# One inference step of a small decoder: the V projection's sample tile with high and low parts side by side, and the small products between V and U moved into V's last column block

## The chip, the cores and the metric

The kernel runs on one core of a Trainium2 chip. The metric is the device time of one execution in microseconds (us). Five engines run side by side, each with a queue of its own that is worked off in order: TensorE (PE; its weight loads are PEld), VectorE (DVE), ScalarE (ACT), GpSimd (POOL) and SyncE (SP), the last of which here only issues DMAs. They wait for each other by semaphores: counters that one engine raises and another waits on.

## What is computed

The reference is one step of a two-layer decoder over 256 prompt tokens and 64 sample tokens (8 sequences of 8). The change lies in the first layer's mixer, which is, cut to what matters:

```python
def chunk_gmlp(x, norm_g, w_in, b_in, sgu_g, w_s, b_s, w_out, b_out):
    h = rmsnorm(x, norm_g)
    z = jax.nn.gelu(h @ w_in + b_in)             # 1024 -> 4096
    u, v = z[..., :2048], z[..., 2048:]
    v = rmsnorm(v, sgu_g)
    # 8 channel groups, chunks of 128 positions (the sample's have 8)
    w = w_s[:, :L, :L] * tril
    mix = einsum('gij,bnjgc->bnigc', w, vg) + b_s
    return (u * mix) @ w_out + b_out, v
```

A dense SwiGLU, a latent attention over a paged cache and an eight-expert SwiGLU layer follow; the diff does not touch them.

## The kernel before

The 320 tokens stand in three tiles: two of 128 prompt rows (t = 0, 1) and one of 64 sample rows (t = 2). Matrix products keep nearly full precision by splitting each operand into a high part (rounded to fp32r) and a low part (the rest): `products` (L1546 and after) issues three matmuls, high x high, high x low and low x high, on lines 1550, 1551 and 1552. `hTp` holds the two parts of the normed input, transposed; its gain is in it, while the row's factor RSTD is applied to the results.

**Weight units.** Weights come in units of 1 MB ([128, 2048] floats), numbered in the order of use: units 0 to 7 are V (two halves h of the 1024 input channels for each of four column blocks n), 8 to 15 are U, 16 to 23 the output projection, and so on. Each passes through three engines: SP loads it into one of six raw slots (L450), ScalarE copies its high part into one of four high slots (`dense_high`, L597 to L603), VectorE subtracts and leaves the low part in the raw slot (`dense_low`, L965 to L969). TensorE raises `unit_used` once for each unit that it has finished; this is the release on which SP loads the unit six later and ScalarE copies the unit four later. TensorE waits for a unit's split in `dense_unit`. On ScalarE and VectorE the copies and splits stand in one queue with their other work: `ahead(i)` puts all of them up to unit i at that place. There is no planner; the order is the program's.

**V.** For each column block n of 512 columns TensorE goes through half 0 and then half 1; in each half through the tiles 0, 1, 2, with 12 matmuls to a tile (4 blocks of 128 channels by three products), all six blocks of one n adding up in three PSUM banks. A tile of a column block has the index o = 3n + t and the bank o mod 8. VectorE then writes `V = bank * RSTD + bias` (L1060, one instruction for each o, "the bias"), ScalarE applies GELU to it (L632). On both engines `ahead(2n + 4)` stands in front of the work on t = 0 of block n: the bias of o = 6 stands behind the split of unit 8, that of o = 9 behind the split of unit 10.

**Between V and U.** When the twelve biases are issued, VectorE multiplies the mixing weights by the mask (L1061). TensorE waits for that (`ws_done`) and for the eighth bias, and issues the small products: two into bank 7 (L1613) that replicate an 8 x 8 corner of the weights for the sample rows, and a spread of RSTD over all rows into bank 6 (`spread_rms`, L1542). VectorE copies both out (L1063, L1064) and builds the sample's mixing weights in eight products (L1066).

**U and after.** U is computed transposed: 16 column blocks c of 128, two to a unit, 24 matmuls of 320 columns each. The third block waits for the copies above. Meanwhile ScalarE squares V (L637) and VectorE norms it, tile by tile, with one unit's split between the first and second tile (L1074 is the norm's last instruction). Only then does VectorE scale the U blocks (L1081), in order, with `ahead(D_U + c // 2 + 3)` in front of each; ScalarE applies GELU to each (L643) and copies the next unit. 48 mixing products follow on TensorE (L1638, L1639; the first eight blocks need U's scaled banks free, the last eight the gating's), the gating on VectorE (L1095, L1096), and the output projection, which starts on the whole gating.

**POOL's queue** opens with the load of the page table, and then waits for the normed V, which it stores.

Of the kernel before, what the change touches and what calls it, by code (L numbers as in the profile page):

```python
# [42 lines left out]
def yoco_step(nc, xp, xs_in, c_lat, c_kr, ptab, consts, cols, b_v, sgu_g, w_in, wsT, b_s, w_out,  # L43
# [6 lines left out]
    with ctx:  # L50
# [22 lines left out]
        def area(kb, *shape, r=False):  # L73


            n = 1
            for s in shape:
                n *= s
            assert int(kb * 256) + n <= ARENA and kb * 32 == int(kb * 32)
            name = f"at{kb}_{n}" + ("_r" if r else "")  # L80
            if name not in placed:
                placed[name] = nc.alloc_sbuf_tensor_at(name.replace(".", "_"), [P, n], f32r if r else f32,
                                                       offset=slab_at + int(kb * 1024))
            v = placed[name][:, :]
            if len(shape) == 2:
                return v.rearrange("p (a b) -> p a b", a=shape[0])
            if len(shape) == 3:
                return v.rearrange("p (a b c) -> p a b c", a=shape[0], b=shape[1])
            if len(shape) == 4:
                return v.rearrange("p (a b c d) -> p a b c d", a=shape[0], b=shape[1], c=shape[2])  # L90
            return v
# [22 lines left out]
        Rbc = area(70.5, NTOK)  # L114
        um = area(102.5, 2, NTOK)
        hTp = (area(82.5, KC, NTOK, r=True), area(72.5, KC, NTOK, r=True))
        u_high = [area(k, 8, NTOK, r=True) for k in (44, 82.5)]
        u_low = area(24, 16, NTOK, r=True)

# [106 lines left out]
        x_new, sq_done, stats_mm, rms_ready, scaled = (sem(n) for n in (  # L226
            "residual_columns", "column_squares", "statistics_mm", "rms_ready", "rms_scaled"))

        nsq, nxs, ntr, nht, n_hi, n_lo = (sem(n) for n in (
            "norm_squares", "norm_scaled", "norm_transposed", "norm_evacuated", "norm_high", "norm_split"))  # L230
        ug_hi, ug_lo, ff_hi, ff_lo = (sem(n) for n in ("gated_high", "gated_split", "ff_high", "ff_split"))
# [277 lines left out]
        @block.gpsimd  # L509
        def _(pool):  # L510
            pool.dma_start(pages_i[:, :], ptab).then_inc(s_pt, 16)
            pool.wait_ge(v_norm, 3)
            pool.dma_start(v_s, V[0:NSMP, 2, :]).then_inc(v_out, 16)
            pool.memset(blank, 0.0).then_inc(s_zero, 1)
# [423 lines left out]
        def _(dve):  # L938
# [110 lines left out]
            for o in range(12):  # L1049
                n, t = o // NT, o % NT  # L1050
                R, c = slice(0, ROWS[t]), slice(n * 512, (n + 1) * 512)
                if t == 0:
                    ahead(2 * n + 4)
                if o == 0:
                    dve.wait_ge(s_gm, 16 * 5)
                if t == NT - 1:
                    dve.wait_ge(unit_used, 2 * n + 2)
                else:
                    dve.wait_ge(v_mm, 2 * n + t + 1)
                STT(V[R, t, c], bank[o % 8][R, :], st[R, RSTD + t:RSTD + t + 1], bv_bc[R, c], MUL, ADD).then_inc(v_biased, 1)  # L1060
            TT(ws[:, :, :], ws[:, :, :], triu.unsqueeze(1).to_broadcast([P, N_GROUPS, P]), MUL).then_inc(ws_done, 1)  # L1061
            dve.wait_ge(stats_mm, 1)
            CP(Rbc, bank[6][:, 0:NTOK])  # L1063
            link(CP(wrep[0:64, :, :], bank[7][0:64, 0:64].rearrange("p (g i) -> p g i", g=8)))  # L1064
            for g in range(N_GROUPS):
                i = TT(ws_new[0:64, g, :, :], wrep[0:64, g, :].unsqueeze(1).to_broadcast([64, 8, 8]),  # L1066
                       K[0:64, C_BLK:C_BLK + 64].rearrange("p (b i) -> p b i", b=8), MUL)
            i.then_inc(ws_done, 1)
            for t in range(NT):
                R = slice(0, ROWS[t])  # L1070
                ahead(D_U + min(t + 2, 3))
# [455 lines left out]
        def _(pe):  # L1527
# [61 lines left out]
                    if t == NT - 1:  # L1589
                        i.then_inc(ntr, 1)  # L1590
            for n in range(4):
                for h in range(2):
                    w = dense_unit(2 * n + h, 4, first=n == 0 and h == 0)
                    for t in range(NT):
                        o = NT * n + t
                        if o >= 8 and h == 0:
                            pe.wait_ge(v_biased, o - 7)
                        elif h == 0:
                            pe.wait_ge(n_lo, min(8, o + 1))
                            pe.wait_ge(x_new, o + 1)  # L1600
                        elif n == 0:
                            pe.wait_ge(n_lo, 8)
                        for k in range(4):
                            if o == 0 and h == 0:
                                pe.wait_ge(n_lo, k + 1)
                            i = products(bank[o % 8][0:ROWS[t], :], [x[:, 4 * h + k, tok(t)] for x in hTp],
                                         [x[:, k, :] for x in w], h == 0 and k == 0, h == 1 and k == 3)
                        if h and t < NT - 1:
                            i.then_inc(v_mm, 1)
                    i.then_inc(unit_used, 1)  # L1610
            pe.wait_ge(ws_done, 1)
            pe.wait_ge(v_biased, 8)
            mm(bank[7][0:64, 0:64], K[0:8, C_REP:C_REP + 64], ws[0:8, :, 0:8], start=True, stop=True)  # L1613
            spread_rms(bank[6], RSTD)
            for c in range(16):
                o = 12 + c
                if c % 2 == 0:
# [495 lines left out]
```

## Time and profile before

| | us |
|---|---|
| three runs | 1761.36, 1763.22, 1758.72 |
| their median | 1761.36 |
| the profiled execution | 1757.85 |
| its span (first to last instruction) | 1756.1 |
| TensorE busy in it | 1666.9 (95%) |
| VectorE busy | 1232.3 (70%) |
| ScalarE busy | 950.4 (54%) |

The profiled execution is one run of the program. Times of rows are counted from its span's start. A row of instructions in order of time has its start, its duration, engine, line, operation, what is written and read, the shape, how many were merged into the row, and in brackets how long the engine was idle before it and what it waited for. Matmuls are pipelined: their durations overlap, and the pace is read from one start to the next. Granted clock (PEclk) is the share of TensorE's 2.4 GHz; 0.50 is 1.2 GHz.

### The profile page before, as it was taken

The numbers are of one execution on the slowest core, as the hardware profiler recorded it, in microseconds if no ns is written. First come the engines' busy times: TensorE is split into PE (matmuls) and PEld (weight loads), VectorE is DVE, ScalarE is ACT, GpSimd is POOL, SyncE is SP. The second block draws the span as 40 slices with busy tenths as digits, with TensorE's granted clock in tenths as the row PEclk, the third lists the DMA queues.
The fourth block names the chain that finished last, engine by engine and source line by source line (L and its number), as shares of the span: only waits on it lengthen the run. The fifth ranks groups of instructions, "written<-read, shape, count | busy, mean of one in ns | idle before, by whom it ended". The sixth has DMA issues, their size and how long they took to land.

```text
span 1756.1 us, 24189 instructions
## 1 busy us (share of the span) xinstructions
PE 1666.9 (95%) x8674; PEld 1398.7 (80%) x8674; DVE 1232.3 (70%) x1578; ACT 950.4 (54%) x1178; POOL 95.6 (5%) x160
## 2 busy tenths in 40 slices
PE   7999999999988899999998999999999999999993
PEld 5798999999866767777776688888888888888882
DVE  5467455553567575565636888888898888888883
ACT  5344343432434454444422577777777777777771
POOL 0000000000001102221100200000000000000001
PEclk9999999999989999999998999999999999999997
DMA  8472434443331101111115699999999999999993
GB/s 323 136 284 90 160 127 145 152 140 122 114 145 39 31 0 40 44 37 30 30 49 228 268 388 390 378 377 381 369 391 360 400 363 392 367 386 382 374 357 103
DMA packets 77244, 390.39 MB, mean 222 GB/s; under 512 B 8768, under 2 KB 19280, under 8 KB 40112
## 3 DMA queue, kind: packets, MB, share of 16 engines
q1 hardware_dynamic: 65264, 355.49, 53.1%
q0 software_dynamic: 9024, 25.06, 4.4%
q10 hardware_dynamic: 2880, 8.83, 1.3%
q8 instruction: 48, 0.79, 0.2%
q14 instruction: 28, 0.23, 0.0%
HBM read 371.90 MB, written 17.45 MB: 222 GB/s over the span
## 4 chain that ended last, share of the span: by engine, by line
issue 45%; PE 40%; DVE 10%; ACT 2%; DMA 1%; POOL 1%; DVEq 0%; SPq 0%; POOLq 0%; ACTq 0%; PEldq 0%
PE bank L1550 11%; PE bank L1552 11%; PE bank L1551 11%; PE bank L1826 2%; DVE sks L1279 1%; ACT at L806 1%; PE bank L1746 1%; POOL expert_inputs L559 1%; DVE rs_t L958 1%; DVE rs_t L959 1%; DVE st L1333 1%; DMA at<-in_w_in 0%; PE bank L1961 0%; PE bank L1879 0%; PE bank L1771 0%
## 5 line engine op out<-in xcount | busy, mean ns | idle before, releaser
L1550 PE MATMUL bank<-at_r,at_r 128*128 128x512 f32 (+3 forms) x2076 | 756.0, 364 | 12.6 <-DVE at_r L1193 2.4
L1552 PE MATMUL bank<-at_r,at_r 128*128 128x512 f32 (+3 forms) x2076 | 746.5, 360 | 0.0
L1551 PE MATMUL bank<-at_r,at_r 128*128 128x512 f32 (+3 forms) x2076 | 745.6, 359 | 0.0
L1358 DVE TENSOR_TENSOR at_r<-at,at_r 128x2048 fp32r<-128x2048 f32 x264 | 597.0, 2289 | 80.7 <-ACT at_r L846 75.8
L846 ACT ACTIVATE at_r<-at 128x2048 fp32r<-128x2048 f32 x264 | 495.9, 1911 | 1.1 <-PE bank L1552 1.1
L1550 PEld LDWEIGHTS bank<-at_r,at_r 128*128 128x128 f32 (+1 forms) x2076 | 386.4, 186 | 67.0 <-DVE at_r L1358 4.6
L1552 PEld LDWEIGHTS bank<-at_r,at_r 128*128 128x128 f32 (+1 forms) x2076 | 386.2, 186 | 54.5
L1551 PEld LDWEIGHTS bank<-at_r,at_r 128*128 128x128 f32 (+1 forms) x2076 | 386.8, 186 | 50.3
L969 DVE TENSOR_TENSOR at_r<-at,at_r 128x2048 fp32r<-128x2048 f32 x56 | 128.0, 2288 | 99.7 <-ACT at_r L603 99.6
L603 ACT ACTIVATE at_r<-at 128x2048 fp32r<-128x2048 f32 x57 | 109.0, 1913 | 129.8 <-PE bank L1552 120.1
L1279 DVE TENSOR_REDUCE sks<-at 128x8 f32<-128x1024 f32 x64 | 77.8, 1216 | 79.0 <-ACT at L806 79.0
L806 ACT ACTIVATE at<-bank 128x512 f32<-128x512 f32 x128 | 69.4, 594 | 94.4 <-PE bank L1552 83.7
L1550 PE MATMUL bank<-at_r 128*128 128x512 f32 x256 | 105.5, 412 | 7.7 <-DVE at_r L1268 7.7
L883 ACT ACTIVATE at_r<-bank 128x256 fp32r<-128x256 f32 x88 | 33.8, 384 | 133.0 <-PE bank L1980 132.9
L1552 PE MATMUL bank<-at_r 128*128 128x512 f32 x256 | 100.4, 392 | 0.0
L1551 PE MATMUL bank<-at_r 128*128 128x512 f32 x256 | 100.1, 391 | 0.0
L895 ACT ACTIVATE at<-bank 128x256 f32<-128x256 f32 x88 | 33.8, 385 | 63.7 <-PE bank L1552 63.7
L1550 PEld LDWEIGHTS bank<-at_r 128*128 128x128 f32 x256 | 48.1, 188 | 20.3 <-DVE at_r L1268 11.1
L1552 PEld LDWEIGHTS bank<-at_r 128*128 128x128 f32 x256 | 48.1, 188 | 10.7
L1551 PEld LDWEIGHTS bank<-at_r 128*128 128x128 f32 x256 | 48.3, 189 | 8.1
L532 POOL DMA_DIRECT2D at<-in_c_lat x64 | 34.4, 538 | 303.1 <-issue 303.1
L1121 DVE TENSOR_TENSOR at<-bank,at 128x320 f32<-128x320 f32 x22 | 10.8, 490 | 54.3 <-PE bank L1552 54.2
(311 smaller groups left out, 1303.6 us busy)
## 6 DMA issues: line engine op xcount, KB each, us to landing
at<-in_m_un SPq DMA_DIRECT2D x264, 1024.0 KB, 4.9
at<-in_d_gu SPq DMA_DIRECT2D x22, 1024.0 KB, 4.8
at<-in_w_in SPq DMA_DIRECT2D x16, 1024.0 KB, 6.6
at<-in_d_down SPq DMA_DIRECT2D x11, 1024.0 KB, 4.9
at<-in_w_out SPq DMA_DIRECT2D x8, 1024.0 KB, 6.7
at<-in_c_lat POOLq DMA_DIRECT2D x64, 128.0 KB, 2.3
expert_inputs<-at POOLq DMA_DIRECT2D x2, 3072.0 KB, 21.9
at<-in_w_o SPq DMA_DIRECT2D x2, 2048.0 KB, 10.4
```

Of the source, the lines that this page charges most:

```text
L532: pool.dma_start(Cpg[par][:, p, :], c_lat[bass.ds(page, 1)].rearrange("a p r -> (a p) r"))\
L603: A(dense_high_part[h], raw[i], ACT.Copy).then_inc(u_hi, 1)
L806: i = A(sjunk[:, 4 * hf:4 * hf + 4, :], bank[2 * (p % 2) + hf].rearrange("p (h d) -> p h d", h=4), ACT.Square)
L846: A(high_part[hi_slot[q]], raw[raw_slot[q]], ACT.Copy).then_inc(u_hi, 1)
L883: A(hmT[0][:, j % 2, :, :], bank[4 + j % 2][:, 0:2 * P].rearrange("p (k s) -> p k s", k=2), ACT.Copy).then_inc(e_trd, 1)
L969: TT(low_part[i], raw[i], dense_high_part[h].bitcast(f32), SUB).then_inc(u_lo, 1)
L1279: RED(sks[:, p, :], sjunk, AX, ADD).then_inc(kk_red, 1)
L1358: TT(low_part[raw_slot[q]], raw[raw_slot[q]], high_part[hi_slot[q]].bitcast(f32), SUB).then_inc(u_lo, 1)
L1550: mm(out, xh, wh, start=first, stop=False)
L1551: mm(out, xh, wl, start=False, stop=False)
L1552: return mm(out, xl, wh, start=False, stop=last)
L1826: mm(o, Cpg[par][:, p, r * P:(r + 1) * P], PT[:, p, :], start=(p == 0), stop=False)
```

## The change

hS, of the size [128, 8, 128], holds for each of the 8 channel blocks the 64 sample columns of the high part and, side by side with them, the 64 of the low part. POOL fills it with two copies, in front of its wait for the normed V, when the eighth low column is there. A sample block then takes two matmuls per channel block instead of three: hS against the high weights and hS against the low weights. Rows 0 to 63 of its bank hold what the high part gives, rows 64 to 127 what the low part gives (with low x low now among it). VectorE's bias of a sample tile becomes two instructions, the second waiting for the first: the low rows with the bias added, then the high rows with that result added.

TensorE's order in a column block becomes (h, t) = (0,0), (0,1), (1,0), (1,1), (0,2), (1,2); the units are released after (0,2) and (1,2). The small products stand in front of the last column block, with their two waits. VectorE's mask product stands behind the bias of o = 5, and its copies and the eight products of the sample's mixing weights behind the bias of o = 9.

```diff
+        hS = area(24, KC, 2 * NSMP, r=True)
...
         def _(pool):
             pool.dma_start(pages_i[:, :], ptab).then_inc(s_pt, 16)
+            pool.wait_ge(n_lo, 8)
+            for part in range(2):
+                nc.gpsimd.tensor_copy(hS[:, :, part * NSMP:(part + 1) * NSMP],
+                                      hTp[part][:, :, 2 * P:NTOK].bitcast(f32)).then_inc(hs_done, 1)
             pool.wait_ge(v_norm, 3)
...
-                STT(V[R, t, c], bank[o % 8][R, :], st[R, RSTD + t:RSTD + t + 1], bv_bc[R, c], MUL, ADD).then_inc(v_biased, 1)
-            TT(ws[:, :, :], ws[:, :, :], triu.unsqueeze(1).to_broadcast([P, N_GROUPS, P]), MUL).then_inc(ws_done, 1)
-            dve.wait_ge(stats_mm, 1)
-            CP(Rbc, bank[6][:, 0:NTOK])
...
+                add, rs = bv_bc[R, c], st[R, RSTD + t:RSTD + t + 1]
+                if t == NT - 1:
+                    link(STT(V[R, t, c], bank[o % 8][NSMP:2 * NSMP, :], rs, add, MUL, ADD))
+                    add = V[R, t, c]
+                STT(V[R, t, c], bank[o % 8][R, :], rs, add, MUL, ADD).then_inc(v_biased, 1)
+                if o == 5:
+                    TT(ws[:, :, :], ws[:, :, :], triu.unsqueeze(1).to_broadcast([P, N_GROUPS, P]), MUL).then_inc(ws_done, 1)
+                if o == 9:
+                    dve.wait_ge(stats_mm, 1)
+                    CP(Rbc, bank[6][:, 0:NTOK])
+                    link(CP(wrep[0:64, :, :], bank[7][0:64, 0:64].rearrange("p (g i) -> p g i", g=8)))
+                    for g in range(N_GROUPS):
...
             for n in range(4):
-                for h in range(2):
-                    w = dense_unit(2 * n + h, 4, first=n == 0 and h == 0)
-                    for t in range(NT):
...
-                    i.then_inc(unit_used, 1)
-            pe.wait_ge(ws_done, 1)
-            pe.wait_ge(v_biased, 8)
-            mm(bank[7][0:64, 0:64], K[0:8, C_REP:C_REP + 64], ws[0:8, :, 0:8], start=True, stop=True)
-            spread_rms(bank[6], RSTD)
+                if n == 3:
+                    pe.wait_ge(ws_done, 1)
+                    pe.wait_ge(v_biased, 8)
+                    mm(bank[7][0:64, 0:64], K[0:8, C_REP:C_REP + 64], ws[0:8, :, 0:8], start=True, stop=True)
+                    spread_rms(bank[6], RSTD)
+                for h, t in ((0, 0), (0, 1), (1, 0), (1, 1), (0, 2), (1, 2)):
+                    if t != 1:
+                        w = dense_unit(2 * n + h, 4, first=n == 0 and h == 0)
...
+                    if n == 0 and t == NT - 1:
+                        pe.wait_ge(hs_done, 2)
+                    for k in range(4):
...
+                        if t < NT - 1:
+                            i = products(bank[o % 8][:, :], [x[:, 4 * h + k, tok(t)] for x in hTp],
+                                         [x[:, k, :] for x in w], first, last)
+                        else:
+                            mm(bank[o % 8][:, :], hS[:, 4 * h + k, :], w[0][:, k, :], start=first, stop=False)
+                            i = mm(bank[o % 8][:, :], hS[:, 4 * h + k, :], w[1][:, k, :], start=False, stop=last)
+                    if t == NT - 1:
+                        i.then_inc(unit_used, 1)
+                    elif h:
+                        i.then_inc(v_mm, 1)
```

## Rows read from the trace of the kernel before

**Rows 1.** The page: its first line, and SP's loads of w_in.
```profile
span 1756.1 us, 24189 instructions
...
at<-in_w_in SPq DMA_DIRECT2D x16, 1024.0 KB, 6.6
```

**Rows 2.** PE in order of time: unit 2's first product, its sample block, unit 3's first.
```profile
32.68 0.39 PE L1550 MATMUL bank<-at_r,at_r 128*128 128x512 f32 x1
...
38.12 0.40 PE L1550 MATMUL bank<-at_r,at_r 128*64 128x512 f32 x1
...
40.88 0.39 PE L1550 MATMUL bank<-at_r,at_r 128*128 128x512 f32 x1
```

**Rows 3.** Order of time: splits of units 1 to 3, first sample product, POOL's fill.
```profile
20.75 2.28 DVE L969 TENSOR_TENSOR at_r<-at,at_r 128x2048 fp32r<-128x2048 f32 x1
...
26.95 4.49 DVE L969 TENSOR_TENSOR at_r<-at,at_r 128x2048 fp32r<-128x2048 f32 x2
...
21.72 0.40 PE L1550 MATMUL bank<-at_r,at_r 128*64 128x512 f32 x1
...
103.43 0.54 POOL L514 MEMSET at<- 128x512 f32 x1
```

**Rows 4.** Order of time: unit 5's first product (unit 4 released), split of unit 8, bias.
```profile
57.28 0.39 PE L1550 MATMUL bank<-at_r,at_r 128*128 128x512 f32 x1
...
59.49 2.29 DVE L969 TENSOR_TENSOR at_r<-at,at_r 128x2048 fp32r<-128x2048 f32 x1 [4.67 <-ACT at_r L603]
61.70 0.75 DVE L1060 SCALAR_TENSOR_TENSOR at<-bank,st,at 128x512 f32<-128x512 f32 x1
```

**Rows 5.** Order of time, V to U: DVE's last bias, PE's small products and U's first.
```profile
82.09 0.74 DVE L1060 SCALAR_TENSOR_TENSOR at<-bank,st,at 64x512 f32<-64x512 f32 x1 [2.01 <-PE bank L1552]
82.75 1.21 DVE L1061 TENSOR_TENSOR at<-at,K 128x1024 f32<-128x1024 f32 x1
85.38 0.49 DVE L1063 COPY at<-bank 128x320 f32<-128x320 f32 x1 [1.42 <-PE bank L1542]
...
87.12 0.14 DVE L955 TENSOR_SCALAR rs_m<-st 128x1 f32<-128x1 f32 x1
...
84.02 0.33 PE L1613 MATMUL bank<-at,K 8*64 8x64 f32 x2 [1.97 <-DVE at L1061]
...
85.27 0.42 PE L1550 MATMUL bank<-at_r,at_r 128*128 128x320 f32 x1
```

**Rows 6.** Order of time: first square, unit 11's copy, U's loop, mixing, gating, output projection.
```profile
83.53 1.91 ACT L637 ACTIVATE at<-at 128x2048 f32<-128x2048 f32 x1
...
89.63 1.91 ACT L603 ACTIVATE at_r<-at 128x2048 fp32r<-128x2048 f32 x1
...
102.46 0.87 DVE L1081 TENSOR_TENSOR at<-bank,at 128x320 f32<-128x320 f32 x2
105.82 2.29 DVE L969 TENSOR_TENSOR at_r<-at,at_r 128x2048 fp32r<-128x2048 f32 x1 [2.49 <-ACT at_r L603]
...
143.96 0.49 DVE L1095 TENSOR_TENSOR at<-bank,at 128x320 f32<-128x320 f32 x1
...
141.69 0.61 PE L1638 MATMUL bank<-at,at 128*128 128x128 f32 x4
...
157.28 0.43 PE L1639 MATMUL bank<-at,at 64*128 64x64 f32 x2
159.38 0.38 PE L1550 MATMUL bank<-at_r,at_r 128*128 128x320 f32 x1 [1.67 <-DVE at L1096]
```

**Rows 7.** Windows: length, busy us (count) PE, PEld, DVE, ACT, POOL; PEclk; DMA; GB/s.
```profile
85.30:88.00 2.70, 2.70 (x19) 2.70 (x19) 2.45 (x15) 2.52 (x5) 0.00 (x0) 1.00 0.61 211
...
160.00:210.00 50.00, 50.00 (x343) 50.00 (x342) 21.26 (x21) 12.52 (x7) 0.00 (x0) 1.00 0.37 128
...
223.00:225.30 2.30, 0.50 (x4) 0.24 (x2) 2.18 (x3) 2.28 (x2) 0.00 (x0) 1.00 0.46 57
...
226.50:229.90 3.40, 3.40 (x15) 3.40 (x14) 1.86 (x12) 0.00 (x0) 0.00 (x0) 0.50 0.35 149
```

More of the change, by code:

```diff
@@ L227, in yoco_step @@
             "residual_columns", "column_squares", "statistics_mm", "rms_ready", "rms_scaled"))
+        hs_done = sem("sample_columns_side_by_side")
         nsq, nxs, ntr, nht, n_hi, n_lo = (sem(n) for n in (
@@ L1059, in _ @@
                     dve.wait_ge(v_mm, 2 * n + t + 1)
-                STT(V[R, t, c], bank[o % 8][R, :], st[R, RSTD + t:RSTD + t + 1], bv_bc[R, c], MUL, ADD).then_inc(v_biased, 1)
-            TT(ws[:, :, :], ws[:, :, :], triu.unsqueeze(1).to_broadcast([P, N_GROUPS, P]), MUL).then_inc(ws_done, 1)
-            dve.wait_ge(stats_mm, 1)
-            CP(Rbc, bank[6][:, 0:NTOK])
[L1064 to L1068, printed above, removed]
+                add, rs = bv_bc[R, c], st[R, RSTD + t:RSTD + t + 1]
[10 more added lines that the diff above has]
+                    for g in range(N_GROUPS):
+                        i = TT(ws_new[0:64, g, :, :], wrep[0:64, g, :].unsqueeze(1).to_broadcast([64, 8, 8]),
+                               K[0:64, C_BLK:C_BLK + 64].rearrange("p (b i) -> p b i", b=8), MUL)
+                    i.then_inc(ws_done, 1)
             for t in range(NT):
@@ L1591, in _ @@
             for n in range(4):
-                for h in range(2):
-                    w = dense_unit(2 * n + h, 4, first=n == 0 and h == 0)
-                    for t in range(NT):
[L1595 to L1609, printed above, removed]
-                    i.then_inc(unit_used, 1)
@@ L1611, in _ @@
-            pe.wait_ge(ws_done, 1)
-            pe.wait_ge(v_biased, 8)
-            mm(bank[7][0:64, 0:64], K[0:8, C_REP:C_REP + 64], ws[0:8, :, 0:8], start=True, stop=True)
-            spread_rms(bank[6], RSTD)
+                if n == 3:
[6 more added lines that the diff above has]
+                        w = dense_unit(2 * n + h, 4, first=n == 0 and h == 0)
+                    o = NT * n + t
+                    if o >= 8 and h == 0:
+                        pe.wait_ge(v_biased, o - 7)
+                    elif h == 0:
+                        pe.wait_ge(n_lo, min(8, o + 1))
+                        pe.wait_ge(x_new, o + 1)
+                    elif n == 0:
+                        pe.wait_ge(n_lo, 8)
+                    if n == 0 and t == NT - 1:
+                        pe.wait_ge(hs_done, 2)
+                    for k in range(4):
+                        if o == 0 and h == 0:
+                            pe.wait_ge(n_lo, k + 1)
+                        first, last = h == 0 and k == 0, h == 1 and k == 3
+                        if t < NT - 1:
[8 more added lines that the diff above has]
+                        i.then_inc(v_mm, 1)
```

## The prediction

> **What bounds the kernel now.** I read the page first, then the windows of the first 240 us, then the instructions in order of time, engine by engine. The page has one number I need: the span, 1756.1 us [rows 1]. Everything the diff touches lies in the first 142 us; what follows starts when the output projection starts, at 159.38 [rows 6], and only its start can move it.
>
> In the V stage TensorE's products stand back to back: 24 of them, of 512 columns each, take 38.12 - 32.68 = 5.44 us and a sample block of 12 takes 40.88 - 38.12 = 2.76 [rows 2]. So a product costs 0.227 us whether its stationary has 128 or 64 columns.
>
> Behind V the binding engine changes. The last bias of V ends at 82.09 + 0.74 = 82.83 [rows 5]. From there ScalarE's GELU and three squares, VectorE's norm, then a closed loop of ScalarE and VectorE run on: each U unit's split waits 2.49 us for ScalarE's copy [rows 6], never for a product. The gating begins at 143.96, and TensorE, idle 1.67 us, starts the output projection on its last instruction (L1096) [rows 6]. TensorE had finished U at 141.69 [rows 6]. So the end follows the last bias of V, and not the products of V or U.
>
> **The change part by part.**
>
> *Products.* Sample blocks fall from 12 products to 8 and keep the 512 moving columns: 8 x 0.227 = 1.81 us for 2.76. A round of V (two units, six blocks) takes 64 x 0.227 = 14.51 us for 16.40. Four rounds save 7.6 us of TensorE.
>
> *First round.* Unit 1 is now wanted after 24 products instead of 36, at 21.72 [rows 3]. Its low part is being made from 20.75 to 23.03 [rows 3]. TensorE waits until about 23.1, 1.4 us. Two blocks later, at 28.54, it wants the side-by-side columns hS.
>
> *The two POOL copies.* No copy on POOL is in the trace; the nearest row is its 128x512 fill, 0.54 us [rows 3]. The copies can start when the eighth low column is there, near 20.9, so they have 7.6 us, seven times the fills' price. The cost is 0 from below, since before 28.54 nothing waits for them; from above, if each takes 4.49 us (VectorE's splits of two units, eight times the elements [rows 3]), 20.9 + 9.0 = 29.9 and 1.3 us are lost. I take 0, by the fill. POOL's own queue behind them waits for the V norm and loses nothing.
> The Trainium skill ("GPSIMD Engine Reference", 2.1 Instruction dispatch) says that the first call to a freshly loaded GpSimd kernel pays a code load of about 6 us. As an estimate from that page this would put the copies' end near 28, hardly late, and a stall up to 2 us if they begin only at 23; no row here shows such a load. The same notes ("SBUF — State Buffer", two separate sides) make a VectorE instruction with two SBUF inputs and a GpSimd instruction that reads SBUF exclude each other, whoever starts first. VectorE's split of unit 1 is such an instruction and starts the moment that the copies are released; by that rule the copies begin at 23.03 behind it, still in time, or, if POOL wins, unit 1 is late by one copy.
>
> From 28.54, two sample blocks end the round at 32.17. Units 2 and 3 are split by 26.95 + 4.49 = 31.44 [rows 3], in time. Round 1 ends at 46.68, round 2 at 61.19; within round 2 the fifth unit release comes 1.81 earlier, at 59.38.
>
> *A wait that the new order makes, ahead of round 3.* The small products (the ws replication and the RSTD spread) now stand before round 3 and wait for the eighth bias. VectorE runs that bias behind the splits of units 7 and 8, and ScalarE's copy of unit 8 waits for the fifth release. Before, that release came in mid-round; now it comes one sample block before the round's end. The chain's steps, from the same steps in before [rows 4]: the split starts 59.49 - 57.28 = 2.21 after the release (ScalarE's copy lies between), the seventh bias 61.70 - 59.49 = 2.21 behind that, the eighth 0.66 later (82.75 - 82.09 [rows 5]) and lasting 0.74. So 59.38 + 2.21 + 2.21 + 0.66 + 0.74 = 65.20, and TensorE goes on near 65.26: a stall of 4.1 us. Behind it stand the whole of round 3 and U.
>
> *Round 3.* Small products 85.27 - 84.02 = 1.25 us [rows 5], to 66.51; round 3 to 81.02, seventh release at 79.21. Before, the small products and their 1.97 us of waiting lay behind V [rows 5]; U now starts at 81.02 instead of 85.27, 4.25 us earlier.
>
> *The last bias.* The tenth bias stands behind the split of unit 10, whose copy waits for the seventh release: 79.21 + 2.21 + 2.21 = 83.63. Before, that release came one round behind the fifth, 57.28 + 16.40 = 73.68, 8 us ahead of V's end. Then, as moved by the diff, the copies of the spread RSTD and of the replica, and the eight products of the mixing weights: 0.66 to 84.29, and 87.12 - 85.38 = 1.74 [rows 5] to 86.03. The eleventh bias takes 0.66; the sample's is now two instructions, the second waiting for the first: 86.69 to 87.43, then to 88.2. The last bias ends at 88.2 instead of 82.83: 5.4 us late.
>
> *What follows it.* The squares started 83.53 - 82.83 = 0.70 behind the last bias, and unit 11's copy at 89.63, for 1.91 us, behind the three squares [rows 6]; VectorE's second norm row stands behind that unit's split, which thus began near 91.6. The 1.21 us mask product and the 1.74 us that left VectorE's queue here [rows 5] therefore give nothing: ScalarE sets the pace. The first scaled U column moves from 102.46 [rows 6] to 107.8. U's ninth column needs unit 12, split by 105.82 + 2.21 = 108.03 before and 113.4 now; TensorE, starting U at 81.02, is there after eight columns of (141.69 - 85.27)/16 = 3.53 us, at 109.2. It waits 4.2 us, and the earlier start of U is gone. The output projection moves by the full 5.4 us.
>
> *SP's queue.* The loads of units 6, 8, 10 and 12 are issued on later releases (unit 6 at 30.4). The tightest is unit 6: loads of this size land in a median of 6.6 us (page, part 6 [rows 1]), so by about 37, while its copy waits for the release at 44.9. No cost.
>
> *Clock.* A 1.8 us pause ahead of 225.3 was followed by 3.4 us at a granted 0.50, 1.2 GHz instead of 2.4; a 1.97 us pause before 84.02 was not, the clock being 1.00 behind it [rows 5, 7]. The new pauses are longer: 4.1 us ahead of round 3, and 6.4 ahead of the output projection, since the last mix needs only the eighth gating: the mixes take (157.71 - 141.69)/16 = 1.0 us each [rows 6], the last eight start after the first gating (143.96 + 5.4 + about 1) at 150.4 and end near 158.4, and the output projection starts at 159.38 + 5.4 = 164.8. I expect both to fall to 1.2 GHz. At half clock 3.4 us lose 1.7 us of work, at either place on the path (TensorE is full from 160 to 210 [rows 7]). Bounds: 0 and 3.4 us together. The wait at U's ninth column may slow the clock too, but TensorE has some 7 us there before the gating needs it.
>
> **Sum.** 5.4 + 1.7 + 1.7 = 8.8 us. The profiled execution took 1757.85 us, 1.75 around its span; the runs' median is 1761.36. I add the shift to the median: 1770.2 us.
>
> **The rivals.**
> 1. The clock holds in both pauses: 5.4 us, 1766.8. For it: 1.97 us did no harm. Against: the pauses are two and three times that. 0.20.
> 2. POOL is late, or holds unit 1's split back: the first round loses 1 to 2 us more, and all behind it: about 1771.7. For it: no row prices the copies. 0.12.
> 3. The wait ahead of round 3 does not cost: TensorE is held only by the tenth bias. Then the last bias comes at 88.2 - 4.1 = 84.1, and the end shifts by 1.3, 1762.7. For it: nothing, unless the releases come sooner than I read the order. 0.07.
> 4. Faster: the last bias follows V's last product closely, as in before. It decides if the splits of units 8 and 10 are ready when the biases are. Then neither wait exists, V ends at 81.02 - 4.1 = 76.9, and with 1.5 us for the sample's two instructions the last bias ends at 78.5, 4.3 us sooner than 82.83: 1757.0; with unit 1 in time too, 1755.6. Against it: the copies of units 8 and 10 wait for releases that the new order puts a sample block before a round's end. 0.05.
> The forecast (one or both clock losses) keeps 0.56.
>
> **How the numbers follow.** A measurement of this kernel can tell about 0.3%, 5.3 us, from no change. Slower by more: the forecast, rival 2, and half of rival 1, whose 5.4 stands at that bound: 0.56 + 0.12 + 0.10 = 0.78. Faster by more: the far end of rival 4, 0.03. Within: the rest, 0.19. The range goes from just under rival 1 to past both losses and a late POOL: 1764.8 to 1773.8; rivals 3 and 4 and some tails are left out.
>
> **What would show it.** Right: sample blocks of eight products at 0.227 us; a wait of about 1.4 us near 21.7; about 4.1 us of TensorE waiting for a bias before the small products; the last bias near 88 to 90 and no sooner; a wait of some 4 us in mid-U for a split; the output projection starting between 164 and 167. PEclk below 1.00 around 66 and around 166 for the last two terms. Wrong: the last bias of V before 84, a wait of TensorE for POOL, or an output projection that starts at 159 or sooner.

## The result, and the profile after

The changed kernel takes 1773.39 us (median of four runs, 1770.96 to 1774.89) where the kernel before, run beside it, takes 1760.04 (four runs, 1758.54 to 1763.22). The ratio is 1.0074 with a 95% interval of [1.0059, 1.0088]: slower by 13.35 us. The prediction said 1770.2, between 1764.8 and 1773.8. One execution each of three experiments below took 3300 us or more and is left out of its median and ratio.

The profiled execution took 1770.96 us. Its page begins with the span and the busy times:

```profile
span 1769.1 us, 24134 instructions
...
PE 1668.5 (94%) x8642; PEld 1404.1 (79%) x8642; DVE 1235.6 (70%) x1582; ACT 950.4 (54%) x1178; POOL 98.7 (6%) x162
```

TensorE has 7.6 us of products less than before, and is busy 1.6 us longer (1666.9 before). At 1.2 GHz the same products take longer and count as busy for longer (twelve of 512 columns, from 67.34 on, took 5.16 us for 2.72), so busy time hides what was saved and what was lost. The waits show more. This view gives, for TensorE in the first 200 us, the waiting line and its releaser: us in total, times, longest.

```profile
PE bank L1562 <- DVE at_r L975: 5.6, 2, 4.3
PE bank L1562 <- DVE at L1108: 5.5, 1, 5.5
PE bank L1607 <- DVE at L1070: 4.0, 1, 4.0
```

Before, TensorE's waits on VectorE behind V's first product were 1.97 us ahead of the small products and 1.67 ahead of the output projection [rows 5, 6]. Now there are four: 1.28 and 4.31 us for a split, 3.99 ahead of round 3, 5.51 ahead of the output projection. Each stands in TensorE's instructions in order of time, at the end of its row:

```profile
22.98 0.50 PE L1562 MATMUL bank<-at_r,at_r 128*128 128x512 f32 x1 [1.28 <-DVE at_r L975]
...
28.55 0.39 PE L1630 MATMUL bank<-at_r,at_r 128*128 128x512 f32 x1
...
65.34 0.30 PE L1607 MATMUL bank<-at,K 8*64 8x64 f32 x2 [3.99 <-DVE at L1070]
65.57 1.84 PE L1554 MATMUL bank<-K,st 128*128 128x128 f32 x6
67.34 0.79 PE L1562 MATMUL bank<-at_r,at_r 128*128 128x512 f32 x1
...
84.32 0.30 PE L1562 MATMUL bank<-at_r,at_r 128*128 128x320 f32 x1
...
116.95 0.63 PE L1562 MATMUL bank<-at_r,at_r 128*128 128x320 f32 x1 [4.31 <-DVE at_r L975]
...
168.17 0.60 PE L1562 MATMUL bank<-at_r,at_r 128*128 128x320 f32 x1 [5.51 <-DVE at L1108]
```

VectorE in order of time, from the split of unit 8 to that of unit 12:

```profile
61.58 2.29 DVE L975 TENSOR_TENSOR at_r<-at,at_r 128x2048 fp32r<-128x2048 f32 x1 [4.53 <-ACT at_r L609]
63.79 1.40 DVE L1070 SCALAR_TENSOR_TENSOR at<-bank,st,at 128x512 f32<-128x512 f32 x2
...
84.72 2.29 DVE L975 TENSOR_TENSOR at_r<-at,at_r 128x2048 fp32r<-128x2048 f32 x1 [13.17 <-ACT at_r L609]
86.93 0.74 DVE L1070 SCALAR_TENSOR_TENSOR at<-bank,st,at 128x512 f32<-128x512 f32 x1
...
90.87 0.74 DVE L1070 SCALAR_TENSOR_TENSOR at<-bank,st,at 64x512 f32<-64x512 f32 x1
...
111.24 0.87 DVE L1093 TENSOR_TENSOR at<-bank,at 128x320 f32<-128x320 f32 x2
114.60 2.29 DVE L975 TENSOR_TENSOR at_r<-at,at_r 128x2048 fp32r<-128x2048 f32 x1 [2.48 <-ACT at_r L609]
```

The splits of units 8 and 10, ahead of which VectorE is idle 4.53 and 13.17 us until ScalarE's copy is there, are the two places that matter. The eighth bias (second of the two in 63.79), which TensorE waits for ahead of round 3, and the tenth (86.93), with which the last round's biases open, stand behind them. The last bias ends at 90.87 + 0.74 = 91.61, 8.8 us later than before [rows 5]. That lateness is carried without loss or gain to the first scaled U column (111.24 for 102.46 [rows 6]) and to the output projection (168.17 for 159.38 [rows 6]): 8.8 both times.

The windows of the changed kernel (columns as in [rows 7]; the sixth value behind the length, the counts in brackets aside, is the granted clock) show what two of the pauses cost beyond themselves:

```profile
61.00:65.30 4.30, 0.35 (x2) 0.00 (x0) 3.69 (x4) 1.25 (x3) 0.00 (x0) 1.00 0.92 275
65.30:67.30 2.00, 1.96 (x8) 1.61 (x8) 1.42 (x2) 1.07 (x2) 0.00 (x0) 0.55 1.02 349
67.30:72.20 4.90, 4.90 (x13) 3.80 (x13) 2.29 (x1) 1.92 (x2) 0.00 (x0) 0.50 0.10 34
72.20:80.00 7.80, 7.80 (x35) 6.45 (x34) 0.00 (x0) 0.00 (x0) 0.00 (x0) 0.99 0.00 0
...
162.00:168.00 6.00, 0.65 (x5) 0.39 (x3) 5.79 (x15) 3.12 (x7) 0.00 (x0) 0.71 0.01 1
168.00:173.00 5.00, 4.83 (x23) 4.86 (x24) 5.00 (x14) 0.17 (x1) 0.00 (x0) 0.67 0.00 0
```

Round 3 begins at 1.2 GHz behind its pause, the output projection behind the other. When the first columns of the output projection are added to the residual, the lateness is 223.36 - 213.14 = 10.22 us, 1.43 more than when it began. These are VectorE's rows of that step, of the changed kernel and of the one before:

```profile
223.36 0.88 DVE L1018 TENSOR_TENSOR X<-bank,X 128x320 f32<-128x320 f32 x2
```
```profile
213.14 0.88 DVE L1012 TENSOR_TENSOR X<-bank,X 128x320 f32<-128x320 f32 x2
```

The end is 1769.1 - 1756.1 = 13.0 us late, so 2.8 us more come behind the mixer. In the attention stage both kernels have a stretch of 10.2 us at 1.2 GHz; behind it the changed kernel has two of 6.8, the kernel before one of 3.4. Windows of the changed kernel, then of the one before, where the 0.66 is the 3.4 us inside the five:

```profile
546.80:553.60 6.80, 5.94 (x11) 3.88 (x12) 6.38 (x17) 3.21 (x9) 0.95 (x2) 0.50 0.00 0
570.70:577.50 6.80, 6.80 (x26) 5.05 (x25) 4.55 (x19) 2.14 (x7) 0.00 (x0) 0.50 0.00 0
```
```profile
536.00:541.00 5.00, 4.06 (x9) 2.71 (x10) 4.86 (x9) 3.09 (x8) 0.00 (x0) 0.66 0.01 3
```

One profile can't settle an excess of this size. The kernel before, unchanged, took between 1756.09 and 1764.96 us in the 24 executions beside later experiments, and the longer ones tend to have the lower mean granted clock (1756.09 at 0.983, 1764.02 at 0.978).

### The profile page after: what moved, and what is told of

It is laid out like the page before. It is cut to its first block, busy times and chain, and to the rows that moved or that the text cites. A ratio compares the mean times of both kernels' runs of the same rounds, so it can differ in the third digit from the quotient of the medians.

```text
span 1769.1 us, 24134 instructions
## 1 busy us (share of the span) xinstructions
PE 1668.5 (94%) x8642; PEld 1404.1 (79%) x8642; DVE 1235.6 (70%) x1582; ACT 950.4 (54%) x1178; POOL 98.7 (6%) x162
## 4 chain that ended last, share of the span: by engine, by line
issue 45%; PE 38%; DVE 12%; ACT 3%; DMA 1%; POOL 1%; DVEq 0%; SPq 0%; POOLq 0%; ACTq 0%; PEldq 0%
PE bank L1562 10%; PE bank L1563 10%; PE bank L1564 10%; PE bank L1847 2%; DVE sks L1291 1%; DVE at_r L975 1%; ACT at L812 1%; PE bank L1767 1%; ACT at_r L609 1%; POOL expert_inputs L565 1%; DVE rs_t L964 1%; DVE rs_t L965 1%; PE bank L1792 1%; PE bank L1814 1%; DVE st L1345 1%
## 5 line engine op out<-in xcount | busy, mean ns | idle before, releaser
L1562 PE MATMUL bank<-at_r,at_r 128*128 128x512 f32 (+3 forms) x2044 | 745.3, 365 | 22.2 <-DVE at_r L975 5.6
L1564 PE MATMUL bank<-at_r,at_r 128*128 128x512 f32 (+3 forms) x2044 | 734.5, 359 | 0.0
L1563 PE MATMUL bank<-at_r,at_r 128*128 128x512 f32 (+3 forms) x2044 | 734.1, 359 | 0.0
L1562 PEld LDWEIGHTS bank<-at_r 128*128 128x128 f32 x256 | 48.1, 188 | 20.5 <-DVE at_r L1280 11.2
L1564 PEld LDWEIGHTS bank<-at_r 128*128 128x128 f32 x256 | 48.1, 188 | 10.7
L1133 DVE TENSOR_TENSOR at<-bank,at 128x320 f32<-128x320 f32 x22 | 10.8, 490 | 54.3 <-PE bank L1564 54.2
## 6 DMA issues: line engine op xcount, KB each, us to landing
at<-in_w_o SPq DMA_DIRECT2D x2, 2048.0 KB, 10.2
```

Source lines behind the costliest of these rows:

```text
L1562: mm(out, xh, wh, start=first, stop=False)
L1563: mm(out, xh, wl, start=False, stop=False)
L1564: return mm(out, xl, wh, start=False, stop=last)
```

## The experiments

The theory to test: the loss is not in what the change adds, but in two splits of U units (8 and 10) that stand ahead of a bias in the queues while their release now comes late in a round; and in the clock that falls in the pauses. Rivals: the move of the small products alone, or the side-by-side products alone, costs it. Edits are shown against the changed kernel unless another is named; ratios are against the kernel before on the same chip, with a 95% interval. The shift of a step is its start less the same step's start in the kernel before.

**The split of unit 8 behind the biases of o = 6 and 7.**

```diff
                 if t == 0:
-                    ahead(2 * n + 4)
+                    ahead(2 * n + (3 if n == 2 else 4))
+                if o == 8:
+                    ahead(8)
```

> The changed kernel, but VectorE writes the seventh and eighth bias before it splits unit 8. Theory A (the end follows V's last bias, which is late because biases stand behind the splits of units 8 and 10): the 4.0 us wait ahead of round 3 and the 3.3 us that the slowed clock cost behind it go; U starts at 77.0 instead of 84.3; the tenth bias still stands behind unit 10's split, so the last bias ends at 84.3 (91.6 in the changed kernel, 82.8 before) and the output projection starts at 160.8 (168.2; 159.4): 7.4 us faster than the changed kernel, near 1766. Rival B (the side-by-side products, the two-step bias or POOL's copies cost the time themselves): no faster than the changed kernel, 1773. Rival C (only the clock behind the pauses costs): 3.3 us faster at the most, 1770.

1764.56 us, ratio 1.0024 [1.0012, 1.0036]; 8 to 9 us less than the change's two medians (1773.39 above, 1772.68 when it was run again below). TensorE no longer waits ahead of round 3, and no clock falls there: the small products start at 60.87 instead of 65.34.

```profile
60.87 0.32 PE L1609 MATMUL bank<-at,K 8*64 8x64 f32 x2
```

The last bias is 1.2 us later than before the change (8.8 in it), and the output projection too. The split of unit 10 (77.16, at the end of an idle time of 7.34 us) still holds the tenth bias.

**The split of unit 10 behind the last bias.**

```diff
-                    ahead(2 * n + 4)          # VectorE and ScalarE, t == 0
+                    ahead(2 * n + (3 if n == 3 else 4))
+                if o == 11:                   # ScalarE
+                    ahead(10)
```

> The changed kernel, but the biases and copies of round 3 stand ahead of unit 10's split on VectorE, and ScalarE copies unit 10 after the tenth and eleventh GELU. Theory A: the wait ahead of round 3 (4.0 us) and the slowed clock behind it stay, V's last product ends at 84.3 as in the changed kernel, and the last bias follows 1.5 us later, at 85.9 instead of 91.6; the output projection starts near 162.5, 5.7 us faster than the changed kernel, near 1767.5. Rival B: 1773. Rival C: 1773, since no clock changes.

1765.02 us, ratio 1.0020 [1.0005, 1.0035]. The wait ahead of round 3 stays at 4.0 us; the tenth bias no longer waits for a split. The last bias is 2.5 us late. So either wait alone keeps the kernel behind the one before.

**Both edits together.**

> Both edits together. Theory A: no wait ahead of round 3, V's last product ends at 77.0, the last bias at 78.5, 4.3 us sooner than before the change; no wait in mid-U; the output projection starts at 155.1, but TensorE has then paused for 6 to 7 us and loses 1.5 us to the clock, so some 13 us faster than the changed kernel and 0 to 3 us faster than before the change: 1757 to 1761. Rival B: still well above 1765. Rival C: near 1769.

1757.84 us, ratio 0.9982 [0.9972, 0.9992]: now faster than before. VectorE's rows around the tenth bias, and TensorE's first output projection product:

```profile
71.01 0.75 DVE L1074 SCALAR_TENSOR_TENSOR at<-bank,st,at 128x512 f32<-128x512 f32 x1 [0.80 <-PE bank L1568]
...
78.14 0.74 DVE L1074 SCALAR_TENSOR_TENSOR at<-bank,st,at 64x512 f32<-64x512 f32 x1
78.81 2.27 DVE L977 TENSOR_TENSOR at_r<-at,at_r 128x2048 fp32r<-128x2048 f32 x1
...
155.46 0.61 PE L1566 MATMUL bank<-at_r,at_r 128*128 128x320 f32 x1 [5.97 <-DVE at L1112]
```

The bias now waits for a product and no longer for a copy, and the split follows the last bias. The last bias ends at 78.9, where the prediction's fourth rival had put it (78.5) for the case that the splits hold nothing up; the output projection starts 3.9 us sooner than before. The two places, with the clock loss behind the first of them, account for all of the last bias's lateness.

**The clock held in the pauses.** Products whose results nobody reads fill the wait ahead of round 3 (27 of 320 columns) and the one ahead of the output projection (24 of 128); the waits themselves stay.

```diff
                 if n == 3:
+                    pe.wait_ge(v_biased, 2)
+                    for _ in range(27):
+                        mm(bank[1][:, 0:NTOK], hS[:, 0, :], hTp[0][:, 0, :], start=True, stop=True)
...
+            pe.wait_ge(gu_done, 9)
+            for _ in range(24):
+                mm(bank[4][:, tok(0)], V[:, 0, 0:P], ws[:, 0, :], start=True, stop=True)
             pe.wait_ge(gu_done, 16)
```

> The changed kernel with idle products put into its two pauses: 27 of 320 columns ahead of round 3 and 48 small ones of the mixing's form (24 pairs of passes) ahead of the output projection; their results are overwritten. Theory A with the clock as a term of its own: the 4.0 us wait stays, but the clock is 1.00 behind it and the last bias ends at 88.3 instead of 91.6; the output projection starts at 164.9 at full clock, which gives another 1.5: 4.8 us faster than the changed kernel, near 1768.5. Rival C: the loss goes nearly whole, 1762 or below. Rival B: 1773.

1763.29 us, ratio 1.0012 [1.0000, 1.0024], 9 to 10 us less than the change's two medians. TensorE in order of time, VectorE's last bias, and a window:

```profile
60.75 4.12 PE L1607 MATMUL bank<-at_r,at_r 128*128 128x320 f32 x27
64.90 0.29 PE L1610 MATMUL bank<-at,K 8*64 8x64 f32 x2
65.12 1.07 PE L1554 MATMUL bank<-K,st 128*128 128x128 f32 x6
```
```profile
87.29 0.74 DVE L1070 SCALAR_TENSOR_TENSOR at<-bank,st,at 64x512 f32<-64x512 f32 x1
```
```profile
65.00:72.20 7.20, 7.20 (x35) 5.93 (x35) 3.57 (x3) 2.86 (x3) 0.00 (x0) 1.00 0.31 107
```

The clock stays at 2.4 GHz behind a wait just as long. The last bias then ends at 88.0 instead of 91.6, within 0.2 of the forecast's 88.2; the shift at the first residual column is the same 5.2 as at the last bias, so the output projection's 1.4 are gone too. That is 5.0 us. The two spans differ by 6.1 (1769.1 - 1763.0). The other 1.1 are what is left of more: by 580, without the low stretch near 238 and with one of 3.4 us in the attention stage for the two of 6.8, this kernel is 10.6 us ahead of the changed one, and then it loses 4.5 of that again. In the median it gains 9 to 10 us, 5 more than the theory had forecast (1768.5), and its time is nearer to that of the rival by which the clock alone costs (1762 or below). In the mixer that rival does not hold: the last bias and the first residual column are still 5.2 us late at full clock. But in the whole time the clock weighs more than the theory gave it, in part through stretches far behind the pauses, which no run here explains.

**The move alone**, on the kernel before: the small products in front of round 3, mask, copies and weights moved as in the change, V as it was.

```diff
+                if n == 3:
+                    pe.wait_ge(ws_done, 1)
+                    pe.wait_ge(v_biased, 8)
+                    mm(bank[7][0:64, 0:64], K[0:8, C_REP:C_REP + 64], ws[0:8, :, 0:8], start=True, stop=True)
+                    spread_rms(bank[6], RSTD)
```

> The kernel before with only the second part of the change: small products ahead of round 3, mask and copies behind the biases of o = 5 and o = 9; products and order of V as before. Theory A: no wait ahead of round 3, since the fifth release comes in mid-round and the eighth bias (63.7) is there when round 3 may start (65.5); V only grows by the small products, so the last bias ends at 84.0 instead of 82.8 and the output projection starts 1.2 us later, behind a pause of 5 us that costs 1.4 more: 1762 to 1763. Rival (the move itself is what costs): a wait of some 4 us ahead of round 3 here too, and 1768 or more.

1763.34 us, ratio 1.0012 [1.0001, 1.0023]. No wait ahead of round 3 exists: the eighth bias stands in mid-round there. The last bias is 1.1 us late, behind a split of unit 10 that begins 1.1 us later than before; ahead of the output projection a pause of 5.2 us opens, the clock falls (a stretch of 6.8 us), and the first residual column is 3.0 us late. So the wait ahead of round 3 needs the side-by-side order as well.

**The side-by-side products alone**, on the kernel before: hS, the new order of halves and tiles, two biases; the small products stay behind V.

> The changed kernel with the second part taken back: side-by-side products and the new order of V, the small products, mask and copies behind V as before. Theory A: no wait ahead of round 3 (nothing there waits for the eighth bias); the tenth bias still stands behind unit 10's split, so the last bias ends near 81.2, 1.7 us sooner than before although V's products end at 75.7, 6 us sooner; mask and small products follow and take back most of it, and the output projection starts between 158 and 160: 1759 to 1762, no change that can be told. Rival B (the side-by-side products or the two-step bias cost): 1765 or more.

1761.80 us, ratio 1.0008 [0.9995, 1.0021]: no change that can be told. The last bias is 1.6 us early (forecast 1.7), but the output projection 1.1 late, at 160.5 (forecast 158 to 160). TensorE's wait ahead of the small products, a window from inside it, and VectorE's last scaled block say why:

```profile
82.40 0.47 PE L1631 MATMUL bank<-at,K 8*64 8x64 f32 x2 [6.59 <-DVE at L1071]
```
```profile
78.40:88.60 10.20, 6.20 (x23) 5.75 (x24) 7.38 (x27) 8.40 (x10) 0.00 (x0) 0.50 0.36 121
```
```profile
143.01 0.49 DVE L1091 TENSOR_TENSOR at<-bank,at 128x320 f32<-128x320 f32 x1 [1.42 <-PE bank L1562]
```

The 7.6 us that TensorE saves turn into a 6.6 us wait for VectorE's mask product, and the clock falls within it, at 78.4. U then runs late enough that VectorE waits for its last product, which it did not before (TensorE's U ended at 141.69 there [rows 6], ahead of its use by little). By the ratios the move costs 2.1 us and the products 1.4 (0.0012 and 0.0008 of 1760; for the products the interval takes in no cost at all), and both together 13: the loss needs both, since only with the small products in front of round 3 does the late eighth bias stop TensorE in mid-V.

**The closed loop of U opened**, on the kernel with both splits moved: each U unit is copied one pair of columns sooner, and VectorE takes unit 11 later.

```diff
-                    ahead(D_U + c // 2 + 3)       # ScalarE, U
+                    ahead(D_U + c // 2 + 4)
...
-                ahead(D_U + min(t + 2, 3))        # VectorE, norm
+                ahead(D_U + (2, 2, 3)[t])
```

> Both biases ahead of their splits, as in the third experiment, and two more places in the queues: ScalarE copies each U unit one pair of blocks sooner, ahead of the GELUs that VectorE's next split waited behind, and VectorE norms the second tile before it splits unit 11. Theory A (behind V the closed loop of ScalarE and VectorE sets the end): VectorE's 2.49 us waits in U go, its first scaled block comes near 97, it catches up with TensorE at the ninth block, and the output projection is set by TensorE's U and the gating: it starts near 151.5 instead of 159.4 (155.5 in the third experiment): 1751 to 1753. If TensorE or the loads bind instead: no better than the third experiment, 1757 to 1758.

1753.56 us (forecast 1751 to 1753), ratio 0.9955 [0.9940, 0.9970]. VectorE's split follows the first scaled columns with no wait (2.49 us before [rows 6]), and the output projection starts at 150.83, 8.55 us sooner than before:

```profile
96.57 0.87 DVE L1097 TENSOR_TENSOR at<-bank,at 128x320 f32<-128x320 f32 x2
97.37 2.27 DVE L977 TENSOR_TENSOR at_r<-at,at_r 128x2048 fp32r<-128x2048 f32 x1
```
```profile
150.83 0.38 PE L1566 MATMUL bank<-at_r,at_r 128*128 128x320 f32 x1 [1.67 <-DVE at L1112]
```
```profile
152.20:155.60 3.40, 3.40 (x15) 3.40 (x14) 3.40 (x10) 0.00 (x0) 0.00 (x0) 0.51 0.00 0
```

Of the 8.55 us only 7.0 are left at the first residual column, for the clock falls here behind a pause of 1.67 us, the same pause that left it at 1.00 before [rows 6, 7].

**The changed kernel again.**

> The changed kernel itself, with more runs on the chip of the others, for the 3 us that its median was longer than the trace's shift up to the middle layers (10.2 us at the first output columns; 13.35 in the medians of four runs). Theory: what comes behind is chance, where slow stretches of the clock fall in the attention stage: the median comes to 10 to 11.5 us over the kernel before, 1770 to 1771.5. Rival D: a later start costs the later stages another 3 us in every run: 1773 or more.

1772.68 us (1770.41 to 1776.27, six runs), ratio 1.0072 [1.0055, 1.0088]. The median lies between the two forecasts. That the excess behind the mixer was chance in the first profile is not borne out: the second has the two 6.8 us stretches in the attention stage too (at 548.8 and 572.7), and is 10.7 us late at the first residual column and 15.1 at the end. Other stretches do differ between the two profiles of this one kernel: behind the same 4.31 us pause in U the clock was low for 3.4 us in the first and for 6.8 in the second.

**A delay alone**, on the kernel before: twelve copies whose results are overwritten, ahead of the gating.

```diff
             ahead(D_OUT + 2)
+            for _ in range(12):
+                link(CP(bs_bc[:, :, tok(0)], bs_raw))
```

> The kernel before with nothing of the change, and 12 idle copies of VectorE ahead of the gating (each waits for the one before it), some 8.5 us: TensorE's V and U are as before, the output projection only starts later. It tells whether the 2 to 3 us that the changed kernel loses behind its first output columns, in ten runs of two jobs, follow from the late start as such. If they do (rival D): 8.5, the 1.4 of the slowed clock behind the longer pause, and 2.5: 12.4 us over the kernel before, 1772. If they do not: 9.9 us, 1770 or a little less, and the excess belongs to the changed V stage or to chance.

1769.77 us, ratio 1.0066 [1.0052, 1.0079]. VectorE and TensorE in order of time:

```profile
145.45 8.69 DVE L1084 COPY at<-at 128x1024 f32<-128x1024 f32 x12
```
```profile
156.91 1.22 PE L1640 MATMUL bank<-at,at 128*128 128x128 f32 x4 [4.08 <-DVE at L1098]
```

The 8.7 us of copies cost 10.8 in the medians; by the ratio it is 9.1 to 13.9, which takes in both forecasts (9.9 and 12.4). Part of the rest has a place: the delay opened a 4.1 us pause in the mixing, and the second half of the mixing ran at 1.2 GHz (155.9 to 176.4). Another microsecond was lost ahead of the delay, in a low stretch behind the 1.97 us pause before the small products, which the kernel before does not have: the first scaled U column came at 103.43 for 102.46. In this profile the first residual column is 15.0 us late and the end 15.7: only 0.7 more come behind the mixer, where the change has 2.8. In this execution lateness by itself does not make that excess.

**The opened loop with the clock held**: as above, with twelve unread products ahead of the output projection, and a third copy on POOL, whose result is unread as well, that starts as unit 2's split ends and unit 3's begins. TensorE also waits for that copy in round 1, where it has long been there.

```diff
+            pool.wait_ge(u_lo, 3)
+            nc.gpsimd.tensor_copy(area(28, KC, NSMP, r=True), hTp[0][:, :, 2 * P:NTOK].bitcast(f32)).then_inc(hs_done, 1)
...
-                    if n == 0 and t == NT - 1:
-                        pe.wait_ge(hs_done, 2)
+                    if n < 2 and t == NT - 1:
+                        pe.wait_ge(hs_done, 2 + n)
...
+            pe.wait_ge(gu_done, 9)
+            for _ in range(12):
+                mm(bank[4][:, tok(0)], V[:, 0, 0:P], ws[:, 0, :], start=True, stop=True)
             pe.wait_ge(gu_done, 16)
```

> The seventh experiment with 24 idle products of the mixing's form in TensorE's pause ahead of the output projection, and a third POOL copy of the same form as the two of the change, into unused space, released while VectorE goes from the split of unit 2 straight into that of unit 3. Clock: no slow stretch behind the projection's start, 1.4 us faster than the seventh experiment, about 1752.5; if the products do not hold the clock, 1754. The third copy: if a copy and a split with two SBUF inputs exclude each other, it ends only behind the split, 2.5 us or more after its start; if the first copy of the changed kernel was long (2.60 us; the second 0.61) because it was the first of its kind, the third takes 0.6 us.

1750.27 us, ratio 0.9957 [0.9944, 0.9971], as without the products, where 1.4 us less had been forecast. The clock holds (window below), but the products took 2.95 us for a pause of 1.67 and made the output projection start 1.4 us later, at 152.23: what one gives the other takes, and the first residual column stands where it stood (7.1 us early for 7.0).

```profile
152.20:155.60 3.40, 3.40 (x26) 3.40 (x25) 3.40 (x10) 0.00 (x0) 0.00 (x0) 1.00 0.00 0
```

This kernel, the opened loop without these products and the kernel with both splits moved beat both the kernel before and the changed one.

POOL's third copy, and the splits that ran beside it on VectorE:

```profile
29.28 2.61 POOL L519 CAST at_r<-at_r 128x512 fp32r<-128x512 f32 x1 [5.24 <-DVE at_r L979]
```
```profile
26.92 4.49 DVE L979 TENSOR_TENSOR at_r<-at,at_r 128x2048 fp32r<-128x2048 f32 x2
```

It takes 2.61 us and ends at 31.89, 0.48 behind the second split (26.92 + 4.49 = 31.41); the two splits take 4.49 us as before the change [rows 3].

## Why the prediction was right

Direction and range held, and the path was the one forecast. The size fell short: 8.8 us were forecast and 13.35 measured. That the range held is in part luck: counted from the forecast's base of 1761.36 it allowed a shift of 3.4 to 12.4 us, and the kernel before, run beside, came out at 1760.04. The top of the range was there for a late POOL, which did not come; what filled it were a longer stretch of low clock and a loss behind the mixer that the forecast did not have. Step by step, forecast and measured:

| | forecast | measured |
|---|---|---|
| TensorE waits for unit 1 until | 23.1 | 22.98 |
| first product with hS | 28.54 | 28.55 |
| small products start (wait before them) | 65.26 (4.1) | 65.34 (3.99) |
| U starts | 81.02 | 84.32 |
| split of unit 10 | 81.42 | 84.72 |
| last bias ends | 88.2 | 91.61 |
| wait at U's ninth column | 4.2 | 4.31 |
| output projection starts | 164.8 | 168.17 |
| clock loss there | 1.7 | 1.43 |

*The two waits*, ahead of round 3 and at U's ninth column. Right to 0.1 us. Moving the split of unit 8 takes the first away and moving that of unit 10 the second, and with both moved the last bias is where the rival without waits had it.

*The first clock loss, mis-sized.* The sum took one stretch of 3.4 us at half clock, 1.7 us. The stretch behind the wait ahead of round 3 was 6.8 us long (65.5 to 72.3): the small products took 2.00 us for 1.25, and the twelve products behind them 5.16 (67.34 to 72.50) for 2.72. That is 3.2 us, nearly all of what separates U's start, the last bias and the output projection from their forecasts (3.3 to 3.4). The forecast itself named 3.4 for both places together as the upper bound; the two took 4.6.

*The mixer's sum.* 5.4 + 1.7 + 1.7 = 8.8 forecast; 5.5 + 3.3 + 1.4 = 10.2 measured at the first residual column.

*POOL's copies.* Cost 0, as taken, but not at the price taken (the fill's 0.54 us each). POOL's two copies and VectorE's split of unit 1, in the changed kernel:

```profile
20.79 3.16 POOL L516 CAST at_r<-at_r 128x512 fp32r<-128x512 f32 x2 [18.64 <-DVE at_r L984]
```
```profile
20.64 2.28 DVE L975 TENSOR_TENSOR at_r<-at,at_r 128x2048 fp32r<-128x2048 f32 x1
```

The first copy took 2.60 us, the second 0.61. The first ended at 23.4, 0.47 behind the split's end at 22.92, as if it had stood still while the split ran. The Trainium skill ("SBUF — State Buffer", two separate sides) says that a VectorE instruction with two SBUF inputs and a GpSimd instruction that reads SBUF keep each other out for a whole instruction. These rows agree, and so does the third copy above, which no first call can explain: it took 2.61 us and ended 0.48 behind a split. The load at a first call that the prediction named is in no run here: what the first copy takes beyond the split's end is 0.47 us, no more than the third's.

*The release before the output projection.* The pause was forecast at 6.4 us and was 5.5, with the clock at 1.2 GHz behind it as forecast.

*What the forecast did not have.* The 2.8 us (13.0 less 10.2) behind the mixer. The profiles show where: in the attention stage the lateness grows from 10.2 to 14.3 us between 440 and 580, most of it around the two 6.8 us stretches, and 1.3 come back later. Why the stretches are longer there is open. Both profiles of the change have them, and that of the side-by-side products alone; the split of unit 10 moved and the opened loop have one of 6.8; those of the delay, of both splits moved and of the held clock have none behind the stretch of 10.2 that the kernel before has too. The code there is the same in all of them, so it may hang on when each pause falls; no run tells that apart.

Of the prediction's rivals, the clock that holds and the wait that does not cost are shut out by the windows and by the experiments on each; a late POOL by the product at 28.55, on time to 0.01 us; the faster one by the last bias at 91.61.

## What to carry to other kernels

When work is reordered, ask what stands ahead of each result in the *other* engines' queues: an item placed there because its release used to come early becomes a stopper when the release moves, and moving that item behind the result may turn the same change from a loss into a gain (here from 1.0074 to 0.9982). Time saved on an engine that is not the bound comes back as a pause, and on TensorE a pause can cost a second time through the clock, so cost a new wait with the stretch at half clock behind it, and with more than one length of it. Where a pause can't be avoided, unread products can hold the clock: they paid where they ended with the wait (27 of them in a wait of 4 us), and gave nothing where they outlasted it (2.95 us in a wait of 1.67).

## What the runs showed that was not expected

- The low clock came in stretches of 3.4, 6.8 or 10.2 us (and longer ones near 960, at the end and, with 20.5 us, in the delayed mixing), not of one length: 6.8 behind the 4.0 us pause ahead of round 3, 3.4 in one execution and 6.8 in another behind the 4.3 us pause in U, 10.2 around the 6.6 us pause in the run of the side-by-side products alone.
- The same pause of 1.67 us ahead of the output projection left the clock at 1.00 in the kernel before [rows 6, 7] and dropped it for 3.4 us with the loop opened; the 1.97 us pause ahead of the small products left it at 1.00 in the kernel before [rows 5, 7] and was followed by 6.8 us of low clock in the run of the delay (84.2 to 91.0). The length of the pause alone does not decide.
- A POOL copy of 128x512 elements took 0.61 us with no split on VectorE beside it and 2.60 to 2.61 beside one; the split was not slowed (2.28 us).
